# Small expert blocks computed in two column strips, and paired with large blocks, in a two-layer mixture-of-experts kernel

## The edit

1. The bound between large and small is 64 tokens (was 80). Blocks are reordered into pairs of one large and one small ("mixed"), as many as there are; what is left goes in pairs of two full blocks with 128 columns.
2. In a mixed pair the small block's tokens are stationary (128 by 64) and the weights move (256 columns: 128 of w1, 128 of w3). The two halves of the hidden units go to two strips of 64 columns of the array. The hidden rows are then transposed once, and the down product also runs in two strips, one for each half of the output.
3. The hidden units of a stationary tile are 128 neighbouring columns (were every second one), and w2 is laid out so that a partition gets two runs of 4 KB (was one of 8 KB).
4. The indirect add has a bounds check, so padded slots are left out, where they were added to spare rows; gathers skip padded slots as before. A small block is added as half rows of 2 KB.
5. The routing computes the new order on VectorE and a second index list by two matmuls. In the retention, VectorE adds the four squared pieces of a head, and one ones-matmul instead of four sums them; it is issued later, among the next head's products.

```diff
-SMALL = 5 * P // 8
+SMALL = P // 2
...
-        sum_rows = nc.dram_tensor("sum_rows", [SEQ + P, D], F32, kind="Internal").ap()
+        sum_rows = nc.dram_tensor("sum_rows", [SEQ + 1, D], F32, kind="Internal").ap()
...
+                dram = (moe_w1[i].rearrange("e (p t) f -> p e (t f)", t=KT), moe_w3[i].rearrange("e (p t) f -> p e (t f)", t=KT),
+                        moe_w2[i].rearrange("e (f p) d -> p e f d", p=P))
...
                 with sp.Fori(1, pairs) as it:
+                    e = [block_expert(it * 2 + s) for s in range(2)]
+                    sp.wait_ge(m.g1, it * 2 - 1)
+                    load(0, 0, e[0], m.w1)
+                    sp.wait_ge(m.up, it * 2 - 1)
+                    load(0, 1, e[0], m.w3)
+                    sp.wait_ge(m.up, it * 2)
+                    load(1, 0, e[1], m.w1)
+                    load(1, 1, e[1], m.w3)
                     for s in range(2):
-                        after(sp, m.up, it * 2 + (s - 1))
-                        w2, e = load(s, it * 2 + s)
-                        after(sp, m.y, it * 2 + (s - 1))
-                        load2(s, w2, e)
+                        sp.wait_ge(m.y, it * 2 + (s - 1))
+                        load(s, 2, e[s], m.w2)
...
+                    pool.indirect_dma_start(dst, bass.IndirectOffsetOnAxis(ap=idx_col[:, 2 + s:3 + s], axis=0),
+                                            yb[:, s, 0:W] if halves else yb[:, s, :], None,
+                                            bounds_check=2 * SEQ if halves else SEQ, oob_is_err=False, compute_op=ALU.add).then_inc(m.yo, 16)
+
+                def pair(it, halves):
+                    pool.wait_ge(m.xt, it * 2 + 2)
+                    gather(1, it * 2 + 3, it * 4 + 4)
+                    pool.wait_ge(m.xt, it * 2 + 3)
+                    gather(0, it * 2 + 4, it * 4 + 5)
+                    add(0, it * 2, it * 4 + 6, False)
+                    add(1, it * 2 + 1, it * 4 + 7, halves)
...
-                for cc in range(4):
-                    after(pe, s_osq, hd * 4 + (cc + 1))
-                    last = pe.matmul(ps[:, 3, :], ones, osq[:, cc, :], start=(cc == 0), stop=(cc == 3))
-                last.then_inc(s_oss, 1)
+            def head_sum(n):
+                after(pe, s_osum, n)
+                pe.matmul(ps[:, 3, :], ones, osq[:, 0, :], start=True, stop=True).then_inc(s_oss, 1)
...
+                def up_half():
+                    for t in range(KT):
+                        for f in range(FT):
+                            last = pe.matmul(ps[SMALL * f:SMALL * (f + 1), 4, 0:F].rearrange("p (w m) -> p w m", w=2), xTh[:, t, :], expert_up(1, t, f),
+                                             start=(t == 0), stop=(t == KT - 1), tile_position=(0, SMALL * f))
+                            if t == KT - 1:
+                                last.then_inc(m.up if f else m.g1, 1)
...
+                def down_half(it):
+                    w2 = expert(1)[2]
+                    pe.wait_ge(m.hc, it + 1)
+                    pe.wait_ge(m.w2[1], it * 16 + 16)
+                    for f in range(FT):
+                        for half in range(2):
+                            last = pe.matmul(ps[SMALL * half:SMALL * (half + 1), 7, :], half_hT[:, f * SMALL:(f + 1) * SMALL],
+                                             w2[:, f, half * W:(half + 1) * W], start=(f == 0), stop=(f == FT - 1), tile_position=(0, SMALL * half))
+                    last.then_inc(m.y, 1)
...
+                def up_full(s, it, turn_n, turn_rows=P, drained=0):
+                    w1, w3, _ = expert(s)
+                    ...
+                    up(s, 4 * s, w1).then_inc(m.g1, 1)
+                    after(pe, m.yc, drained)
+                    turn_x(1 - s, turn_n, turn_rows)
+                    pe.wait_ge(m.w3[s], it * 16 + 16)
+                    up(s, 1 + 6 * s, w3).then_inc(m.up, 1)
...
+                for it in mixed_pairs(pe, split):
+                    up_full(0, it, it * 16 + 16, SMALL)
+                    pe.wait_ge(m.xc, it * 2 + 2)
+                    pe.wait_ge(m.w1[1], it * 16 + 16)
+                    pe.wait_ge(m.w3[1], it * 16 + 16)
+                    up_half()
+                    turn_x(0, it * 16 + 32)
+                    pe.wait_ge(m.hm, it * 2 + 2)
+                    pe.transpose(ps[:, 4, F:F + P], half_h, ident).then_inc(m.ht, 1)
+                    after(pe, m.yc, it * 2)
+                    down(0, it)
+                    down_half(it)
+                for it in full_pairs(pe, split, pairs):
+                    up_full(0, it, it * 16 + 16, P, it * 2)
+                    up_full(1, it, it * 16 + 32)
+                    down(0, it)
+                    pe.wait_ge(m.xc, it * 2 + 3)
+                    down(1, it)
```

More of the change, by code:

```diff
@@ L135, in peeled, with mixed_pairs, full_pairs @@
         yield n
[L138 to L144, removed]
+def mixed_pairs(eng, split):
+    yield 0
+    with eng.Fori(1, split) as i:
+        yield i
+def full_pairs(eng, split, end):
+    with eng.Fori(split, end) as i:
+        yield i
 def after(eng, sem, n):
@@ L300, in build @@
         slot_b = small(32).rearrange("p (j k) -> p j k", j=NT)
-        eq = small(512).rearrange("p (k e) -> p k e", k=TOPK)
+        eq_all = small(512)
+        eq = eq_all.rearrange("p (k e) -> p k e", k=TOPK)
+        at_pos, pos_half, pos_odd, pos_step = (eq_all[:, k * BLOCKS:(k + 1) * BLOCKS] for k in range(4))
         wk = small(32).rearrange("p (j k) -> p j k", j=NT)
         cnt = small(12)
+        npair = small(12)
         nblk_b = small(P)
@@ L314, in build, with expert_up @@
         wslot = small(BLOCKS)
+        half_idx = small(BLOCKS).bitcast(I32)
+        half_wslot = small(BLOCKS)
         zero = small(P)
+        assert at <= arena_cols, at
         moe_u = (mubuf, cmubuf)
+        def expert_up(s, t, f):
+            return ring_all[:, s * 6144:s * 6144 + 4096].rearrange("p (w t f m) -> p t f w m", w=2, t=KT, f=FT)[:, t, f]
         def expert(s):
@@ L634, in moe @@
                 pool.wait_ge(mf.ctrl, i + 1)
[L635 to L638, removed]
+                pairs = pool.value_load(ctrl[0:1, BLOCKS:BLOCKS + 1], min_val=3, max_val=PAIRS)
+                split = pool.value_load(ctrl[0:1, BLOCKS + 1:BLOCKS + 2], min_val=2, max_val=PAIRS - 1)
                 def column(at, table, b, n):
@@ L666, in moe @@
                 pool.wait_ge(mf.zeroed, 16)
[L667 to L677, removed]
+                pool.wait_ge(m.xt, 1)
+                gather(0, 2, 3)
+                pool.wait_ge(mf.tok, i * 2 + 2)
+                for it in mixed_pairs(pool, split):
+                    pair(it, True)
+                for it in full_pairs(pool, split, pairs):
+                    pair(it, False)
+                pool.wait_ge(m.xg[0], pairs * 16 + 32)
+                pool.wait_ge(m.xg[1], pairs * 16 + 16)
                 pool.wait_ge(m.yo, pairs * 32)
@@ L779, in moe @@
                 act.wait_ge(mf.ctrl, i + 1)
[L780 to L796, removed]
+                pairs = act.value_load(ctrl[0:1, BLOCKS:BLOCKS + 1], min_val=3, max_val=PAIRS)
@@ new lines, in scale_y, with y_out @@
+                def scale_y(s, it, src, dst, table, added):
+                    act.wait_ge(m.y, it * 2 + (s + 1))
+                    after(act, m.yo, added)
+                    act.activation(dst, src, ACT.Copy, scale=weight(table, it * 2 + s)).then_inc(m.yc, 1)
+                def y_out(s):
+                    banks = ps[:, 5:7, :] if s == 0 else ps[:, 2:4, :]
+                    return banks, yb[:, s, :].rearrange("p (b n) -> p b n", b=2)
+                act.wait_ge(mf.tok, i * 2 + 2)
@@ new lines, in moe @@
+                for it in mixed_pairs(act, split):
+                    silu(0, it)
+                    silu_half(it)
+                    scale_y(0, it, *y_out(0), wslot, it * 32 - 16)
+                    scale_y(1, it, ps[:, 7, :], yb[:, 1, 0:W], half_wslot, it * 32)
+                for it in full_pairs(act, split, pairs):
+                    silu(0, it)
+                    silu(1, it)
+                    scale_y(0, it, *y_out(0), wslot, it * 32)
+                    scale_y(1, it, *y_out(1), wslot, it * 32)
@@ L885, in _ @@
                 for e in range(2):
+                    if e and not isinstance(hd, int):
+                        head_sum(hd)
                     for t in range(KT):
@@ L941, in _ @@
                     turn(n_moe[0], j - 2, mubuf)
-                for half in range(2):
-                    for cc in range(4 * HEADS):
-                        pe.wait_ge(s_wo[cc // 4], 16)
-                        pe.wait_ge(s_yT, 4 * (cc // 4 + 1))
-                        last = pe.matmul(ps[:, 2 * j + half, :], yT[:, cc, j * P:(j + 1) * P], wo[cc // 4][:, cc % 4, half * W:(half + 1) * W],
-                                         start=(cc == 0), stop=(cc == 4 * HEADS - 1))
+                split_at = 3 * HEADS if j == 0 else 4 * HEADS
```

(122 more changed lines are left out.)

163 lines of the change are left out of this document (101 added, 62 removed).

## The computation

```python
def swiglu(t, w1, w3, w2):
    return (jax.nn.silu(t @ w1) * (t @ w3)) @ w2

def moe_ffn(hh, w_router, router_bias, w1, w3, w2, ws1, ws3, ws2):
    ...
    # tokens sorted by expert, each expert padded to blocks of MOE_BLOCK = 128 rows
    def block(acc, inp):
        toks, ws, e = inp
        y = swiglu(hf[toks], w1[e], w3[e], w2[e])
        return acc.at[toks].add((y * ws[:, None]).astype(acc.dtype)), None
    routed, _ = lax.scan(block, jnp.zeros_like(hf), (row_tok..., row_w..., blk_e))
    out = routed + swiglu(hf, ws1, ws3, ws2)
```

## Where the time went without the edit

| what | value |
|---|---|
| time, median of 3 | 2928.09 us |
| the profiled execution's own time; its span | 2932.6 us; 2930.5 us |
| PE busy | 2701.8 us (92%) |
| DVE, ACT, POOL busy | 701.9, 376.4, 417.5 us |
| up products (L1053), 128 moving columns | 2688 matmul records |
| up products (L1053), 80 moving columns | 5888 matmul records |
| down products (L1065), 512 moving columns | 1072 matmul records |
| chain that ended last: PE; DMA | 71%; 16% |

### Its profile

One profiled execution on the slowest core, in us unless ns is written; L12 is line 12 of the kernel. 1 busy time (PEld: TensorE's weight loads), 2 busy tenths in 40 slices (PEclk: granted clock), 3 DMA queues, 4 the chain that ended last, 5 costly groups with the idle time before them and its releaser, 6 DMA issues.

```text
span 2930.5 us, 36075 instructions
## 1 busy us (share of the span) xinstructions
PE 2701.8 (92%) x13892; PEld 1860.8 (63%) x13892; DVE 701.9 (24%) x1173; ACT 376.4 (13%) x533; POOL 417.5 (14%) x582
## 2 busy tenths in 40 slices
PE   4899999999799999999999869578999999999995
PEld 0444444444358888888888633135788888888884
DVE  1403030302151111111111159945211111111112
ACT  1101010110111111111111120031011111111111
POOL 0000000000002222222222200000122222222221
PEclk7899999999889999999999979887999999999998
DMA  9520102020418999999999743412599999999996
GB/s 344 205 76 29 58 29 79 29 78 27 180 66 316 335 327 330 311 305 314 310 309 309 228 157 115 174 47 101 186 335 340 323 307 310 311 313 314 306 314 191
DMA packets 146172, 640.07 MB, mean 218 GB/s; under 512 B 18789, under 2 KB 28433, under 8 KB 93130
## 3 DMA queue, kind: packets, MB, share of 16 engines
q1 hardware_dynamic: 112818, 544.77, 50.9%
q0 software_dynamic: 33312, 94.72, 13.3%
HBM read 596.63 MB, written 63.48 MB: 225 GB/s over the span
## 4 chain that ended last, share of the span: by engine, by line
PE 71%; DMA 16%; DVE 7%; issue 3%; ACT 2%; DVEq 0%; POOLq 0%; POOL 0%; SPq 0%; ACTq 0%
PE ps L1053 26%; PE ps L1065 12%; DMA sum_rows<-arena 11%; PE ps L908 6%; PE ps L916 4%; DVE arena L1474 4%; PE ps L946 3%; PE ps L1045 3%; PE ps L932 3%; DMA ring<-in_mod_w 2%; PE ps L985 2%; PE ps L1131 2%; PE ps L887 2%; PE ps L893 2%; ACT arena L787 1%
## 5 line engine op out<-in xcount | busy, mean ns | idle before, releaser
L1053 PEld LDWEIGHTS ps<-arena,ring 128*128 128x128 f32 x8576 | 1045.4, 197 | 68.1 <-issue 61.1
L1053 PE MATMUL ps<-arena,ring 128*128 128x80 f32 (+1 forms) x8576 | 1049.5, 281 | 6.1 <-DVE arena L1436 6.1
L1065 PE MATMUL ps<-ring,arena 128*128 128x512 f32 x1072 | 486.1, 596 | 2.6 <-ACT arena L787 2.6
L1443 DVE TENSOR_TENSOR arena<-ps,arena 128x256 f32<-128x256 f32 x134 | 56.9, 424 | 1381.7 <-PE ps L1053 1381.7
L660 POOL DMA_INDIRECT sum_rows<-arena x134 | 201.0, 1500 | 1100.2 <-ACT arena L787 1039.1
L1065 PEld LDWEIGHTS ps<-ring,arena 128*128 128x128 f32 x1072 | 193.2, 190 | 196.5 <-issue 192.2
L787 ACT ACTIVATE arena<-ps,arena 128x1024 f32<-128x1024 f32 x134 | 149.2, 1114 | 1183.3 <-DMA sum_rows<-arena 1065.4
L1436 DVE COPY arena<-ps 128x1024 f32<-128x1024 f32 x136 | 165.1, 1214 | 29.2 <-PE ps L1045 29.2
L650 POOL DMA_INDIRECT arena<-u_rows,arena x138 | 140.8, 1020 | 121.4 <-POOL arena L643 120.2
L1474 DVE SCALAR_TENSOR_TENSOR arena<-arena 128x512 f32<-128x512 f32 (+1 forms) x232 | 154.9, 743 | 0.0
L1045 PE MATMUL ps<-cst,arena 128*128 128x128 f32 (+1 forms) x1088 | 143.0, 274 | 8.7 <-DMA arena<-u_rows,arena 6.3
(11 more groups left out here) (219 smaller groups left out, 1603.7 us busy)
## 6 DMA issues: line engine op xcount, KB each, us to landing
ring<-in_moe_w SPq DMA_DIRECT2D x402, 1024.0 KB, 7.3
ring<-in_mod_w SPq DMA_DIRECT2D x20, 2048.0 KB, 13.5
ring<-in_ret_w_in SPq DMA_DIRECT2D x8, 2048.0 KB, 8.9
ring<-in_conv_w SPq DMA_DIRECT2D x6, 2048.0 KB, 16.0
ring<-in_ret_w_in SPq DMA_DIRECT2D x8, 1024.0 KB, 7.7
ring<-in_ret_w_out SPq DMA_DIRECT2D x4, 2048.0 KB, 7.5
ring<-in_mod_w POOLq DMA_DIRECT2D x8, 1024.0 KB, 15.6
ring<-in_shared_w SPq DMA_DIRECT2D x6, 1024.0 KB, 7.7
```

The lines of the kernel that those rows point to most:

```text
L1053: last = pe.matmul(ps[:, bank, f * P:f * P + rows], w[:, t, :].rearrange("p (m f) -> p f m", f=FT)[:, f, :], xT[:, s, t, 0:rows], start=(t ...
L1065: last = pe.matmul(ps[:, 5 + half, :], ex_hT[:, s, f, :], w2[:, f, half * W:(half + 1) * W], start=(f == 0), stop=(f == FT - 1))
```

## A guess before measuring

The prediction took TensorE to bound the block loops, with DMA close behind and the limit after the change. From 2928 us it took 106 (loops 104, retention 10, routing 8 back), about 2822; it predicted 2820 us, range 2755 to 2910.

## On the chip

Faster: a run takes 6.1% less time than it did.

The changed kernel takes 2752.43 us (median of 4 runs, 2746.5 to 2755.61) against 2931.56 us for the one before, run beside it. The ratio is 0.9391, with a 95% interval of 0.936 to 0.9421: 6.1% faster. The time lies just under the range of the prediction (2755 to 2910 us).

The account below looks back on a forecast made before the run.

Parts of the forecast that it names:

- foretold, at 18.3 us: Mixed pair on TensorE: strips side by side, up 3.4 and down 1.7 us, about 18.3 us where two blocks took 23.7.
- TensorE would stop being the limit of a mixed pair: Loops over blocks: with TensorE at about 18.3 us a mixed pair, DMA becomes the limit at 21.9 us.
- DMA carries 3.65 MB a block at 330 GB/s, so a pair takes 21.9 us: Mixed pairs: 3.15 MB of weights plus gathered and added tokens a block, 11.0 us at the rate of a nearly full DMA.
- there would be no new wait beside the bandwidth: Mixed pairs: the six loads of a pair can be issued well before they are needed, so no wait is added.
- TensorE alone sets the pace before, and never idles: Loops before the change: bound by TensorE at 11.84 us a block, DMA close behind at 0.90 to 0.99 of its time.
- the strips might not overlap (2945 us): Rival in mixed pairs: up 6.8, down 3.4 us, pair back at 23.7, plus 0.5 us a pair; slower given 0.09.
- the loops would fall by 104 us: Both loops over blocks: 29 mixed pairs a layer save 1.8 us each, 52 us a layer, 104 in both.
- the retention gives 10 us and the routing takes 8 back: Outside the loops: retention loses 12 ones-matmuls of 0.43 us, 10 us; longer routing gives about 8 us back.

## Afterwards

### Why the prediction was right in direction and too small in size

The main cause of the measured 179 us is that a block of at most 64 tokens costs TensorE far less as two strips, which run side by side: a pair of a large and a small block takes 18.7 us of TensorE instead of 23.7. It was foretold, at 18.3 us. With every expert put in full blocks the kernel took 2889.3 us; leaving out what its added pairs cost, the strips are worth 94 to 104 us of the 179 and the rest of the change 75 to 85 (an estimate from that run).

- **That TensorE would stop being the limit of a mixed pair: right.** It idles 43 us in 600 there, and a pair takes 21.3 us, not 18.7. The idle time is 1.5 us of a pair; most of the other 1.1 us is the same work at a lower granted clock (0.95 in the mean): TensorE was busy for 557 us with 28 pairs, which need some 525.
- **That DMA carries 3.65 MB a block at 330 GB/s, so a pair takes 21.9 us: the step that failed.** (3.65 MB at that rate give 22.1 us for two.) The rate was read where w2 came in runs of 8 KB and TensorE and the adds set the pace; it is no property of the queues. The changed kernel moves 347 GB/s there, and 355 when padded rows are added again (2770.0 us, for 21 MB more). The layout of w2, which the change also alters, was given no term at all. With w2 in runs of 8 KB again the kernel moved 331 to 337 GB/s, a mixed pair took 21.9 us and the kernel 2801.7, inside the range foretold; the 4 KB runs bring 49 us. That this pair agrees with the forecast is luck, as DMA was busy for 0.93 of the time there and the chain of adds held the pair. The pair at 21.3 instead of 21.9 us is 35 us over 59 pairs.
- **That there would be no new wait beside the bandwidth: wrong.** The adds to `sum_rows` follow one another, 10.65 us apart in the mean, two to a pair: 9.7 us to land and 0.96 until the next is issued make the 21.3 us. Two independent sum tensors alone gave 2748.8 us, half of each w2 left unloaded alone gave 2717.5 us, and both together 2606.1 us at 18.7 us a pair. The chain and the weights' bandwidth are two limits at nearly one height.
- **That TensorE alone sets the pace before, and never idles: not quite.** In 1000 to 1100 us it was busy 97.8 of 100 us. The chain of adds was level with it: ScalarE weighed each output only when the add before had landed, so landing 9.8, weighing 1.1 and 1.0 of issue made 11.9 us from add to add, beside TensorE's 11.84 a block, and the blocks took 11.91 in the mean. The adds had 11% of the chain that ended last, 30% between 1000 and 1400 us. The change takes the weighing out of this chain in mixed pairs, which no term of the prediction names. With it the adds of a pair would need about 23.6 us (2 x (9.7 + 2.1), an estimate; no run isolates it), and the strips could have saved next to nothing.
- **Why the 4 KB runs help** is shown as far as this: with one chain of adds the 8 KB runs cost 49 us, with two chains they gain 14 (2734.6 against 2748.8 us). So they cost through the chain, not through the bandwidth of the weights. With them the add of a large block took 11.1 us to land in place of 10.1 (medians), that of a small block 8.8 in place of 9.2, and the two adds of a pair took 22.0 us in place of 21.3. Behind a third of the small blocks' adds the next one waited for ScalarE's output and not for the landing. That the large add's own transfers wait behind longer ones inside a DMA engine would fit, but no run isolates it. The Trainium skill, DMA: Bandwidth & Descriptors, section Queues, rings and completion order, says that an engine takes turns between its queues packet by packet; no trace here shows single turns.
- **That the strips might not overlap (2945 us): not so.** Records of 256 columns start 0.113 us apart. (The terms named for it, 0.5 us on each of 58 pairs and no saving, add up to 2955.)
- **That the loops would fall by 104 us: they fell by 168.** About 35 us are the mixed pairs. About 6 are the 8 full pairs, 22.9 to 23.0 us in place of 23.7: an up product of 32 records, now with neighbouring columns stationary, runs 3.57 us from its start to the next product, where it ran 3.76. No run isolates that. About 20 us are on the side of before: its loops took 1608.5 us, not 67 pairs at 23.7 (1588). Some 12 of them are the start and the end, as the down product comes one block late (the first turning and copy, and a last down product alone); some 9 are the blocks between, at 11.91 us in the mean and not 11.84.
- **That the retention gives 10 us and the routing takes 8 back: half right.** The output projection starts 11.8 us earlier (645.5 against 657.3 us), and the first block 11.3 us earlier. The longer routing took back 2.4 us, not 8: the last shared product before the loop came 11.4 us earlier, where the first shared products of the stage had come 13.8 us earlier.

What stays open: why the mean rate of the hardware queue per busy time rose from before to after, also with all blocks full; whether the bandwidth limit alone lies at 21.3 us a pair or a little lower; and how much the lower clock after each wait adds to the pair once the chain of adds is broken up (granted clock 0.97 with two sum tensors, 1.00 with both limits gone).

### What to carry to other kernels

When a fast engine is to be made faster, list everything that repeats once per iteration and is hidden under it or level with it, chains of dependent DMAs above all, and add up the whole chain: here landing 9.8, weighing 1.1 and issue 1.0 gave 11.9 us an add and left no room beside TensorE's 11.84. With the weighing taken out it came to 10.65, and two of these are the 21.3 us that a mixed pair then took. A DMA rate read while another engine set the pace is not a ceiling, and a load's layout can matter through what else is in flight, so take it as a term of its own. If removing one suspected limit changes nothing, look at what is waited for now, and remove two together before you drop either.

### What the runs showed of the hardware

- Two column strips of a matmul with 64 stationary columns overlap nearly in full in float32: 0.113 us from one record of 256 columns to the next, and 1.87 us for 8 records of 512 columns, where two records side by side in 0.43 us would make 1.7.
- Runs of 8 KB instead of 4 KB in a third of the load bytes cost 49 us with one chain of indirect adds and gained 14 us with two.
- An indirect add of a block's rows to DRAM, beside loads that keep DMA at 0.97, lands 9.7 us after its issue (median of the execution; 8.3 to 11.3 between 900 and 1500 us).
- After a wait of 5.03 us TensorE's granted clock fell to 0.50, and 32 records took 6.45 us in place of 3.84.
- 21 MB of padded adds cost 17.5 us, and the DMA share rose from 0.97 to 1.00 with them, the rate from 348 to 355 GB/s.
